# Four fixed experts instead of two, two gate blocks loaded outside the weight ring, and the second pair's up half in front of the other experts' dispatch

### What does this kernel compute?

```python
def moe_ffn(h, router_w, router_b, wg, wu, wd):
    b, length, d = h.shape
    x = h.reshape(b * length, d)
    scores = jax.nn.sigmoid((x @ router_w).astype(F32))
    biased = scores + router_b.astype(F32)
    group_score = lax.top_k(biased.reshape(-1, N_GROUPS, EXPERTS_PER_GROUP), TOP_K)[0].sum(-1)
    group_sel = jnp.argmax(group_score, axis=-1)
    in_group = (jnp.arange(N_EXPERTS) // EXPERTS_PER_GROUP)[None, :] == group_sel[:, None]
    _, idx = lax.top_k(jnp.where(in_group, biased, -jnp.inf), TOP_K)
    wts = jnp.take_along_axis(scores, idx, axis=-1)
    wts = wts / wts.sum(-1, keepdims=True)
    gates = jnp.einsum('tk,tke->te', wts, jax.nn.one_hot(idx, N_EXPERTS, dtype=F32)).astype(h.dtype)
    y = jnp.zeros_like(x)
    for e in range(N_EXPERTS):
        he = jax.nn.silu(x @ wg[e]) * (x @ wu[e])      # 1024 -> 512
        y = y + gates[:, e:e + 1] * (he @ wd[e])       # 512 -> 1024
    return y.reshape(b, length, d)
```

### What was edited?

Four experts (4, 5, 6, 7) are fixed instead of two, so 12 weight blocks are known before the ranking. Six stand in the ring as before. Two, the m = 0 halves of the third and the fourth expert, go into buffers outside the ring (`extra_a` in the arena, `extra_b` in `act_t` and `o_delta`), which are free at that time. The other four of the second pair follow in ring slots as the first pair frees them, without a wait for the ranking. The first dispatch covers 128 slots instead of 64. TensorE multiplies the first pair, then m = 0 of the second pair, then down of the first pair, then m = 1 of the second pair, and only then does the dispatch of the others, in which down of the second pair is set before the next block. The plan still has 14 blocks; a heavy expert of two blocks now follows the second pair of experts directly, as it did before. The loads after the known ones stand in a branch on SyncE, since the FULL plan loads the fixed experts again.

```diff
-FIXED = (4, 5)
-FIXED_CAP, FIXED_SLOTS = 32, 64
+FIXED = (4, 5, 6, 7)
+FIXED_CAP, FIXED_SLOTS = 32, 128
-UNITS = ((0, 1), (8, 9), (2,), (5,), (10, 11), (3,), (6,), (12, 13), (4,), (7,), (14, 15))
+UNITS = ((0, 1), (2, 3), (4,), (7,), (10, 11), (5,), (8,), (12, 13), (6,), (9,), (14, 15))
+EXTRA_AT = ((2, 0), (3, 0))
-LEAN_CAP = (FIXED_CAP,) * 2 + (128,) * 3 + (64,) * 3 + (32,) * 8
+LEAN_CAP = (FIXED_CAP,) * 4 + (128,) * 3 + (64,) * 3 + (32,) * 6
...
+        def expert_slot(eng, layer, n0, plan, n, r, m):
+            if n < 2 and (r, m) in EXTRA_AT:
+                i = EXTRA_AT.index((r, m))
+                eng.wait_ge(S(f"extra_full{i}"), (16, 32)[i] * (layer + 1))
+                return [extra_a[:, 1024 * c:1024 * c + 1024] if i == 0 else
+                        extra_b[c // 2][:, 1024 * (c % 2):1024 * (c % 2) + 1024] for c in range(4)]
+            k = wait_slot(eng, n0, offset_of(plan, n, r, m))
+            return [ring[:, k, 1024 * c:1024 * c + 1024] for c in range(4)]
...
-                    last = pe.matmul(bank[2 + c // 4][:, (c % 4) * 64:(c % 4 + 1) * 64], h_tok[:, s, c * P:(c + 1) * P],
-                                     sel[:, s, 0:FIXED_SLOTS], start=(s == 0), stop=(s == 1))
+                    last = pe.matmul(bank[2 + c // 4][:, (c % 4) * P:(c % 4 + 1) * P], h_tok[:, s, c * P:(c + 1) * P],
+                                     sel[:, s, 0:FIXED_SLOTS], start=(s == 0), stop=(s == 1))
...
             def experts(plan):
-                nb = block_count(L, 0)
-                rest_of_slots(12 * L + 2, range(4, KC))
-                pe.wait_ge(S("xg_copied"), 12 * L + 10)
-                gates_turned(0, nb)
...
-                for n in range(1, len(plan)):
+                rest_of_slots(range(4, 6))
+                hidden_turned(1)
+                gates_turned(1)
+                rest_of_slots(range(6, KC))
+                outputs(plan, 1)
+                pe.wait_ge(S("xg_copied"), 10 * L + 10)
                 combined(plan, 0)
+                for n in range(2, len(plan)):
...
-            gate_up(LEAN[0], xg[:, :, 0:FIXED_SLOTS], bank[0], (), 12 * L + 1).then_inc(S("gu_done"), 1)
-            outputs(LEAN, 0)
-            pe.wait_ge(S("sel_ready"), 6 * L + 4)
-            rest_of_slots(12 * L + 2, range(4))
+            for m in range(2):
+                pe.wait_ge(S("xg_copied"), 10 * L + 1 + m)
+                gate_up(LEAN, 0, xg_fix[:, :, 0:64], m)
+            gate_up(LEAN, 1, xg_fix[:, :, 64:128], 0)
+            hidden_turned(0)
+            outputs(LEAN, 0)
+            gates_turned(0)
+            gate_up(LEAN, 1, xg_fix[:, :, 64:128], 1)
+            pe.wait_ge(S("sel_ready"), 4 * L + 4)
+            rest_of_slots(range(4))
...
+            def expert_loads(layer, n0):
+                for i in range(KNOWN + EXTRA):
+                    r, m = SEQ[i]
+                    if i == layer + 1:
+                        if layer == 0:
+                            sp.wait_ge(S("o_ms"), 1)
+                        else:
+                            sp.wait_ge(S("o_done"), 4)
+                        sp.dma_start(extra_a, source(expert_row(layer, *EXTRA_AT[0]))).then_inc(S("extra_full0"), 16)
+                    if (r, m) not in EXTRA_AT:
+                        load(n0 + moe_offset(r, m), expert_row(layer, r, m))
+                    elif (r, m) == EXTRA_AT[1]:
+                        sp.wait_ge(S("htok_done"), 4 * layer + 4)
+                        sp.wait_ge(S("ada_sums"), LN_JOBS[2 * layer][-1] + 1)
+                        src = source(expert_row(layer, r, m))
+                        for h in range(2):
+                            sp.dma_start(extra_b[h], src[:, 2048 * h:2048 * h + 2048]).then_inc(S("extra_full1"), 16)
+                sp.wait_ge(S("turns_ready"), layer + 1)
+                def rest(plan):
...
+                    for i in range(RING):
+                        r, m = SEQ[KNOWN + EXTRA + i]
...
+                        load(pos, expert_row(layer, r, m))
+                either(sp, layer, (), rest)
+                for i in range(KNOWN + EXTRA + RING, 3 * N_EXP - 1):
+                    r, m = SEQ[i]
+                    load(n0 + moe_offset(r, m), expert_row(layer, r, m))
```

More of the change, by code:

```diff
@@ L31 @@
 HEADS = 8
-EIN0, EOUT0, MOE0, OIN0, SCRATCH, OOUT0, MOE1, N_SLOTS = 4, 19, 24, 72, 86, 87, 91, 139
+KNOWN, AGAIN, EXTRA = 10, 12, 2
+MOE_POS = 3 * 16 + AGAIN - EXTRA
+EIN0, EOUT0, MOE0 = 4, 19, 24
+OIN0 = MOE0 + MOE_POS
+SCRATCH, OOUT0 = OIN0 + 14, OIN0 + 15
+MOE1 = OOUT0 + 4
+N_SLOTS = MOE1 + MOE_POS
 EIN_AT = (2, 3) + tuple(EIN0 + 2 * q for q in range(2, 6))
@@ L40, with moe_offset, row_of @@
 ADA_FIRST, ADA_PROJ, ADA_EVEN, ADA_MOE0, ADA_ODD, N_ADA = 4, 10, 13, 16, 22, 24
-FIXED = (4, 5)
-FIXED_CAP, FIXED_SLOTS = 32, 64
+FIXED = (4, 5, 6, 7)
+FIXED_CAP, FIXED_SLOTS = 32, 128
 LAST_PARTS = ("part0", "params_or_part1", "consts_or_part2")
-UNITS = ((0, 1), (8, 9), (2,), (5,), (10, 11), (3,), (6,), (12, 13), (4,), (7,), (14, 15))
+UNITS = ((0, 1), (2, 3), (4,), (7,), (10, 11), (5,), (8,), (12, 13), (6,), (9,), (14, 15))
 SEQ = [(r, m) for unit in UNITS for m in range(3) for r in unit]
-LEAN_CAP = (FIXED_CAP,) * 2 + (128,) * 3 + (64,) * 3 + (32,) * 8
+EXTRA_AT = ((2, 0), (3, 0))
+AGAIN_SEQ = [(r, m) for r in range(len(FIXED)) for m in range(3)]
+LEAN_CAP = (FIXED_CAP,) * 4 + (128,) * 3 + (64,) * 3 + (32,) * 6
 def full_cap(r):
-    return T if r < 2 else min(T, 2 * T // (r - 1))
+    return T if r < len(FIXED) else min(T, 2 * T // (r - len(FIXED) + 1))
 LEAN = [b for unit in UNITS for b in ([tuple((r, 0) for r in unit)] if len(unit) == 2 else
                                       [((unit[0], 64 * j),) for j in range(LEAN_CAP[unit[0]] // 64)])]
-FULL = LEAN[:1] + [((r, at),) for unit in UNITS for r in unit for at in range(FIXED_CAP if r < 2 else 0, full_cap(r), 64)]
-SLOTS_PAD = 3 * T
+FULL = LEAN[:2] + [((r, at),) for unit in UNITS for r in unit
+                   for at in range(FIXED_CAP if r < len(FIXED) else 0, full_cap(r), 64)]
+def moe_offset(r, m, again=False):
+    if again:
+        return KNOWN + AGAIN_SEQ.index((r, m))
+    i = SEQ.index((r, m))
+    return i if i < 6 else i - EXTRA if i < KNOWN + EXTRA else i - EXTRA + AGAIN
+def row_of(pos):
+    return pos if pos < MOE0 else pos - OIN0 + MOE0 + 48 if pos < SCRATCH else pos - OIN0 + MOE0 + 47
+MOE_ROW = (row_of(MOE0 - 1) + 1, row_of(MOE1 - 1) + 1)
+REST_PAD = 4 * P + 288
 ALPHA = (2 * DEPTH) ** 0.25
@@ L154, in build_program @@
         sub_g = take(1)
+        unread = take(1)
         phases_at = s_at[0]
@@ L555, in freed, with offset_of, give_back @@
         def freed(plan, n):
-            later = [r for parts in plan[n + 1:] for r, at in parts]
+            later = [r for parts in plan[n + 1:] for r, at in parts] if n >= 2 else []
             return [r for r, at in plan[n] if r not in later]
-        def slot_of(n0, r, m):
-            return at_ring(n0, SEQ.index((r, m)))[0]
+        def offset_of(plan, n, r, m):
+            return moe_offset(r, m, n >= 2 and r < len(FIXED))
+        def expert_slot(eng, layer, n0, plan, n, r, m):
[6 more added lines that the diff above has]
+            return [ring[:, k, 1024 * c:1024 * c + 1024] for c in range(4)]
+        def give_back(act, plan, n, n0, m):
+            for r in freed(plan, n):
+                if n >= 2 or (r, m) not in EXTRA_AT:
+                    act.sem_inc(slot_free[at_ring(n0, offset_of(plan, n, r, m))[0]], 1)
         def either(eng, layer, signals, body, again=None):
@@ L613, in moe_pe, with rest_of_slots @@
             pe.wait_ge(S("sel_ready"), 4 * L + 2)
-            def first_slots():
-                for c in range(KC):
-                    for s in range(2):
-                        last = pe.matmul(bank[2 + c // 4][:, (c % 4) * 64:(c % 4 + 1) * 64], h_tok[:, s, c * P:(c + 1) * P],
-                                         sel[:, s, 0:FIXED_SLOTS], start=(s == 0), stop=(s == 1))
-                    if c % 4 == 3:
-                        last.then_inc(S("xg_done"), 1)
-            def rest_of_slots(base, chunks):
+            for c in range(KC):
+                for s in range(2):
+                    last = pe.matmul(bank[2 + c // 4][:, (c % 4) * P:(c % 4 + 1) * P], h_tok[:, s, c * P:(c + 1) * P],
+                                     sel[:, s, 0:FIXED_SLOTS], start=(s == 0), stop=(s == 1))
+                if c % 4 == 3:
+                    last.then_inc(S("xg_done"), 1)
+            def rest_of_slots(chunks):
                 for c in chunks:
                     if c >= 4:
-                        pe.wait_ge(S("xg_copied"), base + c - 3)
+                        pe.wait_ge(S("xg_copied"), 10 * L + 2 + c - 3)
                     for s in range(2):
@@ L630, in rest_of_slots, with gate_up @@
                     last.then_inc(S("xg_done"), 1)
-            pe.wait_ge(S("sel_ready"), 6 * L + 2)
-            first_slots()
-            def gate_up(parts, x, bk, free, halves=None):
+            def gate_up(plan, n, x, m):
```

(184 more changed lines are left out.)

52 lines of the change are left out of this document (26 added, 26 removed).

### Where does the old version spend its time?

The page is one execution under the profiler, slowest core; times in us unless marked ns, Lnnn a source line. Parts: engine busy times, 40 slices in busy tenths (PEclk is TensorE's granted clock), DMA queues, the critical chain, the costliest instruction groups (busy, mean ns, idle before and its releaser), DMA issues. The chain is left out here.

```text
span 1005.2 us, 15437 instructions
## 1 busy us (share of the span) xinstructions
PE 934.5 (93%) x6284; PEld 520.2 (52%) x6284; DVE 287.3 (29%) x743; ACT 231.9 (23%) x591; POOL 96.1 (10%) x138
## 2 busy tenths in 40 slices
PE   7899999989999898998999989989998999898996
PEld 3344447854333333335878866757974333243333
DVE  1000115457011011115333474465348111011105
ACT  2110045332201010013233441224422211010103
POOL 0020000021000000002000023331112000000000
PEclk9999999999999899999999989999999999999998
DMA  9979794076999999999557340132254999999992
GB/s 383 391 289 431 288 351 177 1 263 267 423 427 428 426 428 429 425 422 428 220 190 266 147 169 2 54 117 85 85 223 185 424 420 429 427 427 426 428 421 82
DMA packets 23312, 299.19 MB, mean 298 GB/s; under 512 B 2688, under 2 KB 2816, under 8 KB 5568
## 3 DMA queue, kind: packets, MB, share of 16 engines
q1 hardware_dynamic: 21744, 292.07, 70.8%
q0 software_dynamic: 1488, 6.03, 1.6%
HBM read 294.95 MB, written 3.15 MB: 297 GB/s over the span
## 5 line engine op out<-in xcount | busy, mean ns | idle before, releaser
L648 PE MATMUL bank<-ring,arena 128*32 128x512 f32 (+1 forms) x1216 | 199.0, 594 | 5.8 <-DMA ring<-slots 5.7
L648 PEld LDWEIGHTS bank<-ring,arena 128*32 128x32 f32 (+1 forms) x1216 | 60.5, 122 | 139.4 <-issue 129.0
L673 PE MATMUL bank<-ring,arena 128*32 128x512 f32 (+1 forms) x608 | 109.5, 643 | 19.6 <-DMA ring<-slots 12.8
L914 DVE TENSOR_TENSOR arena<-arena,bank 128x256 f32<-128x256 f32 x28 | 11.8, 421 | 290.7 <-ACT arena L775 290.7
L1098 PE MATMUL bank<-act_t,ring 128*128 128x256 f32 x384 | 89.1, 386 | 0.4 <-DVE act_t L510 0.4
L1772 PE MATMUL bank<-ring,act_t 128*128 128x512 f32 x192 | 85.7, 599 | 0.3 <-ACT act_t L1951 0.3
L1098 PEld LDWEIGHTS bank<-act_t,ring 128*128 128x128 f32 x384 | 72.1, 193 | 14.5 <-issue 4.2
L673 PEld LDWEIGHTS bank<-ring,arena 128*32 128x32 f32 (+1 forms) x608 | 29.9, 128 | 80.1 <-issue 62.0
L1772 PEld LDWEIGHTS bank<-ring,act_t 128*128 128x128 f32 x192 | 35.4, 190 | 45.9 <-issue 44.7
L681 PE MATMUL bank<-arena 64*128 64x256 f32 x448 | 55.9, 389 | 3.0 <-ACTq L572 1.8
L1010 PE MATMUL bank<-act_t,ring 128*128 128x128 f32 (+1 forms) x384 | 58.1, 310 | 0.0
(11 more groups left out here) (336 smaller groups left out, 1106.3 us busy)
## 6 DMA issues: line engine op xcount, KB each, us to landing
ring<-slots SPq DMA_DIRECT2D x136, 2048.0 KB, 13.0
ring<-slots SPq DMA_DIRECT2D x8, 512.0 KB, 10.3
act_t<-x_t POOLq DMA_DIRECT2D x1, 1024.0 KB, 13.0
ring<-state POOLq DMA_DIRECT2D x1, 1024.0 KB, 5.1
out_st<-arena POOLq DMA_DIRECT2D x4, 256.0 KB, 3.9
out_y<-arena SPq DMA_DIRECT2D x4, 256.0 KB, 2.1
cst<-consts SPq DMA_DIRECT2D x1, 891.5 KB, 32.0
par<-params SPq DMA_DIRECT2D x1, 613.0 KB, 3.7
```

The costliest lines, as they stand in the source:

```text
L648: last = pe.matmul(bk[to:to + wide, :], x[:, 4 * m + c, wide * e:wide * e + wide], w[:, c, 512 * t:512 * t + 512], start=(m == 0 and c == ...
L673: last = pe.matmul(bank[3][to:to + wide, :], ht[:, col + wide * e:col + wide * e + wide], w[:, f, 512 * t:512 * t + 512], start=(f == 0), ...
```

### How long did it take before?

| | us |
|---|---|
| median of 3 runs | 1010.25 |
| lowest and highest run | 1006.72, 1012.6 |
| span of the profiled execution | 1005.2 |
| TensorE (PE) busy in it | 934.5 (93%) |
| DMA queue of SyncE: share of the 16 engines' span | 70.8% |
| HBM read | 294.95 MB |

### What happened to the run time?

New time over old: 0.9964, so close to no change.

The changed kernel takes 1006.47 us (median, 1002.49 to 1009.48) against 1009.59 us before (1004.5 to 1017.53), 20 runs each: ratio 0.9964, 95% interval [0.9947, 0.9982]. It is faster by about 0.4%, where 1.0% was forecast, and the time lies in the forecast range.

The account below looks back on a forecast made before the run. Two close limits were taken to bound the expert stretches: loads at 427 GB/s without pause and TensorE over 90% busy. A gain of 5 us per layer, 10 us in all, gave 1000.5 us, range 993 to 1009.

Parts of the forecast that it names:

- The size, 5 us for each layer: Expert stretches: the end follows a load stream about 5 us ahead, so 5 us gained per layer, 10 us in all.
- a lead of about 10 us: Expert stretches: two blocks (9.8 us) loaded in the first pair's pause could put loads about 10 us ahead per layer.
- 8 us of waiting at the heavy expert: Behind the second pair: loads ready at about 821 us wait for the heavy expert's first slot, freed at about 829.
- 14.2 us of dispatch: TensorE in the expert stretches: its work stays the same, including 14.2 us of dispatch.
- Most of TensorE's waits for weights were to shrink: Both layers: waits for weights, 18.5 us before, were expected mostly to shrink, not to vanish.
- Only an idle microsecond or two of TensorE was to be filled: Between gate and up, down and dispatch on TensorE: only an idle microsecond or two is filled.
- The wider first dispatch: First dispatch, 3.8 us for 64 columns: estimated to grow by perhaps 1 to 2 us with 128.
- The longer plan: Over 32 tokens for experts 6 and 7: four or more extra blocks, 1060 us or above; slower by over 0.5%: 0.11.

### Why was the prediction near in its sum and wrong in its outcome?

**Main cause.** The change was worth about 11 us, and 7.4 us of that were lost at one place: in layer 0 TensorE issues one weight load behind its jump to the short plan (LEAN) and then stands idle for 7.18 us in the middle of the other experts' dispatch, until 1.5 us after the next packet of code has arrived. This is read as a jump that lands just before the end of a fetched packet; no trace shows the place itself. With four matmuls added to code that never runs, which only moves the landing place, the kernel took 999.12 us instead of 1006.47, and layer 0's expert stretch 221.0 us instead of 229.6. With 64 such matmuls (256 instructions) the idle time was back (6.04 us) and the kernel took 1008.45 us; with 32 it was gone, at 998.97 us. That the place counts is what these runs show: the idle time recurs at a shift of 256 instructions, near the 251 recorded ones that go with each 16 KB packet, and not at 128. Each jump of TensorE in the profiles took 5.8 to 6.7 us. The fetch can be seen as well: in all three profiled executions with the idle time, a packet of 16 KB on an instruction queue ends 1.3 to 1.5 us before TensorE goes on. With TensorE's branch taken out, the packet that follows 5.7 to 7.0 us behind the jump's own is gone, and q8 moves 50 packets in all instead of 54.

**The size, 5 us for each layer: met, but not by the forecast's steps.** Without the branch on TensorE the changed kernel's expert stretches were 6.7 and 5.0 us shorter than before (one execution each), and it took 998.47 us where 1000.5 was forecast. The same edit on the kernel before gave 1009.56 us, ratio 0.9992 [0.9965, 1.0019]: there the jump is covered by the 7.1 us of matmuls queued ahead of it. The forecast's steps do not add up to 5 us: a lead of about 10 us less 8 us of waiting at the heavy expert (from 821 to 829 us) leaves 2. The wait came about but was shorter: with the branch taken out, the DMA share in layer 1 from 815 to 830 us was 0.71, which is about 4.4 us of standing still. (And 10 us off the median of 1010.25 us are 1000.25, which was put as 1000.5.) As the gain did not come from shorter waits for weights either, as shown below, the agreement in size is in part luck.

**The step that failed: "14.2 us of dispatch" taken as one piece, with nothing put down for the jump inside it.** The prediction carried this duration over from the trace of before, although the change puts new code on both sides of the jump. In layer 0 the dispatch was no longer one piece: 7.18 us of idle time stand in it, and around their end the granted clock was 0.66 over 10 us, where eight matmul records took 5.92 us; they took 3.70 us at a granted clock of 1.00 in the run with four dead matmuls. The jump was already in the trace of before, as a branch instruction of 5.8 and 6.3 us; it was overlooked because the matmuls covered it.

**Most of TensorE's waits for weights were to shrink: wrong.** They were 18.5 us in the two stretches before, 20.3 with the change, 18.9 without the branch. The loads ran ahead, but so did TensorE.

**Only an idle microsecond or two of TensorE was to be filled: too small.** The small waits on VectorE and ScalarE fell from 8.2 us before to 4.3 us in each stretch of the changed kernel without the branch, 3.9 us each, and make up most of what was gained there. The gain came out near the forecast size by another split than forecast. The early blocks are still needed for it: when the two blocks outside the ring were loaded only after the first half product of the first pair, TensorE waited 9.8 and 9.4 us for the second of them, and the kernel took 1027.84 us.

**The wider first dispatch, forecast to grow by 1 to 2 us: wrong.** With 128 columns instead of 64 it took 3.84 us instead of 3.76.

**The longer plan** as the way to a slower time did not come about: the number of matmul records is the same in both profiles (6284).

What stays open: how often the idle time occurs over many executions. It stood in all three profiled executions whose code lay so (7.18, 6.2 and 6.04 us), and in none of the others; the medians fit that. Open is also what sets its length: in the changed kernel the packet starts some 4.4 us after the one weight load that stands behind the jump (271.76 us), and moves in about 1.1 us.

### What carries over to other kernels?

A data-dependent branch is a place with a price of its own: look up how long the jump takes (here 5.8 to 6.7 us), what work is queued ahead to cover it (here 7.1 us), and whether a second fetch follows soon behind the landing (here 5.7 to 7.0 us after the first). "issue" idle time right behind a branch, in one layer and not in its twin, went here with such a second fetch (7.18 us behind one weight load in layer 0, none in layer 1); the packets on q8 showed it, and four dead matmuls in the path not taken tested it, since they only moved the code behind them. A gap behind a branch can also be a plain wait: in the kernel with the two blocks loaded late, SyncE issues nothing for 18.8 us behind its branch in layer 0, until ScalarE frees the ring slot that its next load needs. When two engines are near balance, a load that is moved ahead need not show as fewer waits for loads: count all waits of the engine that works, by releaser, before and after.

### What did the runs show of the hardware that was not expected?

- Where code lies was worth 0.7%: 1006.47 against 999.12 us with the same instructions executed.
- The 16 KB packet of code behind the jump took about 1.1 us, but TensorE stood idle for 6.04 to 7.18 us behind its jump in layer 0, in the three profiled executions with that wait.
- With 32 weight loads each, the 32 products of 128 columns took 3.84 us and those of 64 columns 3.76.
